# A compression stage's page loads: from three issuing queues to two

## The chip, the cores and the metric

The kernel runs on one core of one Trainium2 chip. The metric is the device time of one execution in microseconds (us). The engines are PE (TensorE; PEld is its weight load), DVE (VectorE), ACT (ScalarE), POOL (GpSimd) and SP (SyncE). SP, ACT and POOL can issue DMAs; ACTq, SPq and POOLq are their sequencers, the parts that issue instructions and wait.

## What is computed

One inference step of a decoder layer, for a prompt of 512 tokens and 8 sample sequences of 4 tokens with a past of 2048. The change lies in one part of the sparse attention, the compression of keys and values. For each sample sequence the raw key and value rows of the past lie in 16 physical pages of 128 tokens, found through `page_table`; overlapping blocks of 32 rows, 16 apart, each become one compressed key and one compressed value:

```python
def compress(rows, pe, w1, b1, w2):
    B, T = rows.shape[:2]
    nc = (T - CMP_LEN) // CMP_STRIDE + 1
    ch = rows[:, :(nc + CMP_RATIO - 1) * CMP_STRIDE].reshape(
        B, nc + CMP_RATIO - 1, CMP_STRIDE, NSA_KV_HEADS, HEAD_DIM)
    blocks = jnp.concatenate([ch[:, r:r + nc] for r in range(CMP_RATIO)], axis=2)
    hid = jax.nn.silu(jnp.einsum('bnlgd,ldf->bngf', blocks + pe[:, None, :], w1) + b1)
    return jnp.einsum('bngf,fd->bngd', hid, w2)
```

The compressed keys are then normalised (`rms_norm` with `kc_norm`).

## The kernel before

`build` runs stages one after the other: `project_inputs`, `rwkv`, `compress`, `prompt_attention`, `sample_attention`, `merge_and_route`, `experts`, `combine`. Between two stages every engine meets at a barrier, so a stage's work, its DMAs too, begins only when the stage before is over. Within a stage each engine has its own program, written by hand, that is carried out strictly in its order; semaphores tie the engines together.

`compress` (lines 927 to 1178) works in rounds r = 0 to 4. Round 0 is the prompt's sequence; rounds 1 to 4 take the sample sequences in pairs, (0,1), (2,3), (4,5), (6,7). Of each round:

- The 16 pages of a sequence, 128 KB each, are loaded from `cmp_pool` to one of five buffers of `raw` (`load_sequence`, line 977). The page number is first read from the SBUF tensor `table` into a register (`value_load`, line 983), then the DMA is issued (line 988). Each call runs a loop of two passes; a pass reads the numbers of half of the call's pages and then issues their DMAs.
- DVE sorts a sequence by position with two copies into `byl` (`by_position`, line 1111, copies on line 1119). It waits until all 16 pages have arrived.
- PE does the first matmul of the round, 256 or more small ones (`first`, line 1013, recorded on line 1027); ACT applies Silu (`hidden`, line 1077, recorded on line 1082); PE does the second matmul (`second`, line 1030, recorded on line 1038); DVE normalises (`normalise`, line 1122) with a square root on ACT in the middle (`root`, line 1085, recorded on line 1088); PE transposes the keys (`turn`, line 1042) and DVE copies them out (`turned`, line 1151).

Who issues the pages of a sequence: SP pages 0 to 5, POOL pages 6 to 11, ACT pages 12 to 15. SP loads the rows of the prompt first; beside that, SP and POOL have nothing else to do in the stage. ACT has: its loads stand in its program between the Silus and the square roots, as follows (lines 1069 to 1103).

```python
load_sequence(act, 0, 12, 4, arrived)
...
load_sequence(act, 1, 12, 4, arrived)
act.wait_ge(bias_out, 1)
hidden(0)
root(0)
for b in range(2, 5):
    load_sequence(act, b, 12, 4, arrived)
load_sequence(act, 5, 12, 4, arrived)
hidden(1)
root(1)
load_sequence(act, 6, 12, 4, arrived)
load_sequence(act, 7, 12, 4, arrived)
```

Where the first `...` stands, ACT waits for the prompt's transposes and makes the four copies into `cols` (line 1074) that `first(0)` reads. PE's program is `first(0)`, `second(0)`, `turn(0)`, `first(1)`, `second(1)`, `first(2)`, `turn(1)`, `second(2)`, `first(3)`, `turn(2)`, `second(3)` and so on. A load into a buffer used before (sequences 5 to 7) waits until the sequence that lay there has been sorted.

Of the kernel before, what the change touches and what calls it, by code (L numbers as in the profile page):

```python
# [17 lines left out]
TPR, NB, TS = 512, 8, 4  # L18
# [9 lines left out]
PAGE, NPAGES, PAST = 128, 16, 2048  # L28
# [898 lines left out]
def compress(nc, io, PS, sem, cst, hold, table, kcT_p, vc_p, kcT_s, vc_s):  # L927


    with ExitStack() as ctx:  # L930
# [14 lines left out]
        kdup = t("c_kdup", [P, 2, 2, HD])  # L945

        rows_in = sem("c_rows_in")
        arrived, arrived_pool = ([sem(f"c_arrived{q}{b}") for b in range(NB)] for q in ("", "_pool"))
        sorted_out = sem("c_sorted")
        tr_mm, tr_out = sem("c_tr_mm"), sem("c_tr_out")  # L950
        bias_out, hid_mm, hid_out = sem("c_bias_out"), sem("c_hid_mm"), sem("c_hid_out")
# [4 lines left out]
        def sequences(r):  # L956

            return 2 if r else 1

        def length(r):  # L960

            return NKC_S if r else NKC_P
# [6 lines left out]
        def hidden_of(r):  # L969

            return hid[r % 2] if r else hid0
# [5 lines left out]
        def load_sequence(eng, b, first, count, landed):  # L977

            if b >= NRAW:
                eng.wait_ge(sorted_out, 2 * (b - NRAW + 1))  # L980
            n = count // 2
            with eng.Fori(0, 2) as i:
                pages = [eng.value_load(table[0:1, bass.ds(n * i + (b * NPAGES + first + j), 1)], min_val=0,
                                        max_val=io["cmp_pool"].shape[0] - 1) for j in range(n)]
                for j, page in enumerate(pages):
                    src = io["cmp_pool"][bass.ds(page, 1)].rearrange("a p k t -> p (a k) t")
                    dst = raw[:, b % NRAW, bass.ds(n * i + (first + j), 1)].rearrange("p a k t -> p (a k) t")
                    eng.dma_start(dst, src).then_inc(landed[b], 16)  # L988

        with nc.Block() as block:  # L990
            @block.sync
            def _(sp):
                sp.dma_start(rows[:], io["kvc"][0:TPR, :].rearrange("(i p) n -> p i n", p=P)).then_inc(rows_in, 16)
                for b in range(NB):
                    load_sequence(sp, b, 0, 6, arrived)

            @block.gpsimd
            def _(pool):
                for b in range(NB):
                    load_sequence(pool, b, 6, 6, arrived_pool)  # L1000

            @block.tensor
            def _(pe):
# [62 lines left out]
            @block.scalar  # L1066
            def _(act):
                A = nc.scalar.activation
                load_sequence(act, 0, 12, 4, arrived)
                act.wait_ge(tr_mm, 1)  # L1070
                for kv in range(2):
                    for a in range(2):
                        src = PS[:, 512 * kv + 16 * a:512 * kv + 16 * (a + NKC_P)].rearrange("p (n l) -> p l n", l=16)
                        last = A(cols[:, kv, 16 * a:16 * a + 16, 0:NKC_P], src, ACT.Copy)
                last.then_inc(tr_out, 1)

                def hidden(r):
                    n = sequences(r) * length(r)
                    act.wait_ge(hid_mm, r + 1)
                    for g in range(2):  # L1080
                        for kv in range(2):
                            A(hidden_of(r)[half[g], kv, 0:n], hidden_ps(r, g)[half[kv], 0:n], ACT.Silu,
                              bias=bias[half[kv], 0:1]).then_inc(hid_out, 1)

                def root(r):
                    n = 2 * sequences(r)
                    act.wait_ge(root_in, r + 1)
                    A(ss[0:length(r), 0:n], ss[0:length(r), 0:n], ACT.Sqrt).then_inc(root_out, 1)

                load_sequence(act, 1, 12, 4, arrived)  # L1090
                act.wait_ge(bias_out, 1)
                hidden(0)
                root(0)
                for b in range(2, 5):
                    load_sequence(act, b, 12, 4, arrived)
                load_sequence(act, 5, 12, 4, arrived)
                hidden(1)
                root(1)
                load_sequence(act, 6, 12, 4, arrived)
                load_sequence(act, 7, 12, 4, arrived)  # L1100
                for r in range(2, NPAIR + 1):
                    hidden(r)
                    root(r)

            @block.vector
            def _(dve):
                link = Chain(dve, dchain)
                V = nc.vector
                V.tensor_copy(cols[:, :, :, NKC_P], pe2).then_inc(tr_out, 1)

                def by_position(b):

                    q = b // 2
                    dve.wait_ge(arrived[b], 16 * 10)
                    dve.wait_ge(arrived_pool[b], 16 * 6)
                    if q >= 2:
                        dve.wait_ge(hid_mm, q)
                    for kv in range(2):
                        V.tensor_copy(byl[:, q % 2, kv, :, b % 2, :].rearrange("p l (a c) -> p l a c", c=8),  # L1119
                                      raw[:, b % NRAW, :, kv, :].rearrange("p a (c l) -> p l a c", l=16)).then_inc(sorted_out, 1)  # L1120

                def normalise(r):
                    nk, nb = length(r), sequences(r)
                    dve.wait_ge(kc_mm, r + 1)
                    if r:
                        dve.wait_ge(kT_mm, r)
                    ps = kc_ps(r)[0:nk, 0:nb * 256].rearrange("p (b k n) -> p b k n", b=nb, k=2)
                    link(V.tensor_copy(kraw[0:nk, 0:nb], ps))
                    dve.sem_inc(kc_out, 1)
                    k = kraw[0:nk, 0:nb, 0, :].rearrange("p b (g d) -> p b g d", g=2)  # L1130
                    q = ksq[0:nk, 0:nb].rearrange("p b (g d) -> p b g d", g=2)
                    s = ss[0:nk, 0:2 * nb]
                    s3 = s.rearrange("p (b g) -> p b g", g=2)
                    link(V.tensor_tensor(q, k, k, ALU.mult))
                    link(V.reduce_sum(s3, q, AX_X))
                    link(V.tensor_scalar(s, s, 1.0 / HD, RMS_EPS, ALU.mult, ALU.add))
                    dve.sem_inc(root_in, 1)
                    dve.wait_ge(root_out, r + 1)
                    link(V.reciprocal(s, s))
                    link(V.tensor_tensor(k, k, s3.unsqueeze(3).to_broadcast([nk, nb, 2, HD]), ALU.mult))  # L1140
                    gb = gain[0:nk].unsqueeze(1).unsqueeze(1).to_broadcast([nk, nb, 2, HD])
                    link(V.tensor_tensor(k, k, gb, ALU.mult))
                    if r == 0:
                        for a in range(2):
                            link(V.tensor_copy(kdup[0:nk, :, a, :], k[:, 0]))
                        link(V.tensor_copy(vc_p[0:nk, :], kraw[0:nk, 0, 1, :]))
                    else:
                        link(V.tensor_copy(vc_s[0:nk, 2 * r - 2:2 * r, :], kraw[0:nk, :, 1, :]))
                    dve.sem_inc(normed, 1)

                def turned(r):
                    nk = length(r)
                    dve.wait_ge(kT_mm, r + 1)
                    if r == 0:
                        link(V.tensor_copy(kcT_p[:], PS[:, 1536:1600].rearrange("p (g n) -> p g n", g=2)[:, :, 0:nk]))
                    else:
                        link(V.tensor_copy(kcT_s[:, 2 * r - 2:2 * r, :],
                                           PS[:, 1536:1792].rearrange("p (b n) -> p b n", b=2)[:, :, 0:nk]))
                    dve.sem_inc(kT_out, 1)

                by_position(0)
                dve.wait_ge(hid_mm, 1)
                for kv, name in enumerate(("b1k", "b1v")):
                    link(V.tensor_tensor(bias[half[kv], 0:1], hidden_ps(0, 0)[half[kv], NKC_P:NKC_P + 1], io["P"](name)[half[kv]],
                                         ALU.add))
                dve.sem_inc(bias_out, 1)
                normalise(0)
                turned(0)
                for b in range(1, 4):
                    by_position(b)  # L1170
                normalise(1)
                for r in range(2, NPAIR + 1):
                    if r < NPAIR:
                        by_position(2 * r)
                        by_position(2 * r + 1)
                    turned(r - 1)
                    normalise(r)
                turned(NPAIR)
# [1303 lines left out]
```

## Time and profile before

| | |
|---|---|
| median of 3 runs | 1819.52 us (1818.88 to 1820.55) |
| the profiled execution's own time | 1820.29 us |
| its span, first to last instruction | 1818.6 us |
| PE busy | 1342.2 us (74%) |
| DVE, ACT, POOL busy | 515.0, 261.3, 194.7 us |
| mean granted TensorE clock | 0.853 |
| compress, from the first load to the last copy | about 592 to 698 us |

The profiled execution took 0.77 us more than the median of the runs. Busy time counts compute and weight loads; register, branch and DMA-issuing instructions of SP and ACT are not busy time, so the work of issuing shows only in the views in order of time, under ACTq and SPq. All DMAs that an engine issues one after another stand there in one row: the row's length runs from the first issue's start to the last issue's end, with the number of issues behind the x.

### The profile page before, as it was taken

The page shows a single profiled execution, that of the slowest core. Times are in us where ns is not written, and L with a number is a line of the kernel's source. Part 1 is how long each engine was busy: PE and PEld are TensorE (multiplying, and loading weights), DVE is VectorE, ACT ScalarE, POOL GpSimd, SP SyncE. Part 2 cuts the span into 40 slices and gives each one's busy share as a digit, 9 for nine tenths or more (in the row PEclk, how much of TensorE's full clock was granted, in tenths as well). Part 3 has the DMA queues.
Part 4 walks back from the last instruction along what each step waited for, and adds up shares of the span by engine and source line. Part 5 has one row for each costly group of instructions (what it writes and reads, how often), then busy time and mean ns, then how long its engine had stood idle before and what let it go on. Part 6 is the DMA issues. An engine that isn't in the chain of part 4 may idle for free. (4 is left out here: it accounts for less than half of the span.)

```text
span 1818.6 us, 26138 instructions
## 1 busy us (share of the span) xinstructions
PE 1342.2 (74%) x10496; PEld 835.6 (46%) x10496; DVE 515.0 (28%) x1010; ACT 261.3 (14%) x534; POOL 194.7 (11%) x253
## 2 busy tenths in 40 slices
PE   6999832588885584885438999991798878788782
PEld 4874411477774463552227888451233323333230
DVE  2003378543326353662330111114011101111013
ACT  1000413011111131541000000110111101101110
POOL 0000242000000420211210000002111111101100
PEclk9999955688878696998668999995898989989896
DMA  6021000300001744343524116111899999999984
GB/s 273 19 95 44 37 11 0 74 3 3 2 3 52 240 145 129 100 145 88 171 103 166 70 70 266 70 56 64 321 406 409 407 406 408 409 415 412 410 346 153
DMA packets 82366, 318.15 MB, mean 175 GB/s; under 512 B 25285, under 2 KB 52966, under 8 KB 67566
## 3 DMA queue, kind: packets, MB, share of 16 engines
q1 hardware_dynamic: 66302, 287.15, 41.1%
q0 software_dynamic: 11344, 25.19, 4.3%
q10 hardware_dynamic: 4608, 4.20, 0.7%
q8 instruction: 84, 1.38, 0.3%
q14 instruction: 28, 0.23, 0.0%
HBM read 302.96 MB, written 25.59 MB: 181 GB/s over the span
## 5 line engine op out<-in xcount | busy, mean ns | idle before, releaser
L1830 PE MATMUL PS<-m_hT,second 128*128 128x272 f32 x512 | 125.2, 398 | 22.6 <-DMA m_wb<-in_w_branch 22.6
L1830 PEld LDWEIGHTS PS<-m_hT,second 128*128 128x128 f32 x512 | 98.9, 193 | 43.6 <-issue 22.8
L2245 DVE TENSOR_TENSOR e_g<-e_g,PS 64x512 f32<-64x512 f32 x32 | 22.1, 690 | 331.1 <-ACT e_g L2211 331.1
L244 PE MATMUL PS<-p_hT,p_w 128*128 128x272 f32 (+2 forms) x448 | 105.7, 399 | 6.1 <-DVE p_hT L300 6.1
L2156 PE MATMUL PS<-first,e_xs 128*64 128x512 f32 x352 | 89.2, 664 | 23.1 <-DMA first<-in_w_exp_up 22.4
L2156 PE MATMUL PS<-second,e_xs 128*64 128x512 f32 x352 | 87.2, 652 | 24.4 <-DMA second<-in_w_exp_up 23.7
L244 PEld LDWEIGHTS PS<-p_hT,p_w 128*128 128x128 f32 (+2 forms) x448 | 84.0, 188 | 27.4 <-issue 6.9
L2156 PE MATMUL PS<-e_w,e_xs 128*64 128x512 f32 x320 | 78.9, 650 | 22.0 <-DMA e_w<-in_w_exp_up 21.9
L251 PE MATMUL PS<-p_w,p_hT 128*128 128x512 f32 (+3 forms) x240 | 88.4, 529 | 0.0
L1847 PE MATMUL PS<-second,m_mT 128*128 128x512 f32 (+1 forms) x160 | 71.2, 605 | 1.9 <-DVE m_mT L1927 1.9
L988 POOL DMA_DIRECT2D c_raw<-in_cmp_pool x48 | 35.8, 748 | 328.5 <-issue 325.4
L2156 PEld LDWEIGHTS PS<-first,e_xs 128*64 128x64 f32 x352 | 30.1, 153 | 81.1 <-issue 80.3
L2156 PEld LDWEIGHTS PS<-second,e_xs 128*64 128x64 f32 x352 | 29.7, 150 | 80.4 <-issue 79.6
L1834 PE MATMUL PS<-m_oT,m_wb 128*128 128x272 f32 x256 | 64.0, 393 | 1.1 <-DMA m_oT<-scratch_ob_dram 1.1
L2146 PE MATMUL PS<-cst,e_xe 64*128 64x64 f32 x256 | 33.5, 272 | 40.5 <-DMA e_xe<-scratch_h_dram,e_toks 40.5
L251 PEld LDWEIGHTS PS<-p_w,p_hT 128*128 128x128 f32 (+1 forms) x240 | 41.3, 174 | 46.9 <-issue 42.2
L1926 DVE TENSOR_TENSOR m_sg<-m_sg,PS 128x544 f32<-128x544 f32 x16 | 11.5, 720 | 180.1 <-ACT m_sg L1894 180.1
L2211 ACT ACTIVATE e_g<-PS 64x512 f32<-64x512 f32 x32 | 18.9, 591 | 300.8 <-PE PS L2156 300.8
L1027 PE MATMUL PS<-c_byl,hold 64*64 64x254 f32 x1024 | 58.9, 389 | 4.2 <-DVE c_byl L1119 4.2
L2099 POOL DMA_INDIRECT e_xe<-scratch_h_dram,e_toks x32 | 30.2, 945 | 285.1 <-PE PS L2146 276.4
L2156 PEld LDWEIGHTS PS<-e_w,e_xs 128*64 128x64 f32 x320 | 27.0, 150 | 73.4 <-issue 73.4
L1301 PE MATMUL PS<-a_diag,a_E 128*128 128x128 f32 x320 | 44.0, 285 | 17.9 <-ACT a_pT L1454 13.0
(489 smaller groups left out, 2186.3 us busy)
## 6 DMA issues: line engine op xcount, KB each, us to landing
first<-in_w_exp_gate SPq DMA_DIRECT2D x11, 2048.0 KB, 28.1
first<-in_w_exp_up SPq DMA_DIRECT2D x11, 2048.0 KB, 31.9
first<-in_w_exp_down SPq DMA_DIRECT2D x11, 2048.0 KB, 23.2
second<-in_w_exp_gate SPq DMA_DIRECT2D x11, 2048.0 KB, 27.5
second<-in_w_exp_up SPq DMA_DIRECT2D x11, 2048.0 KB, 32.0
second<-in_w_exp_down SPq DMA_DIRECT2D x11, 2048.0 KB, 23.3
e_w<-in_w_exp_gate SPq DMA_DIRECT2D x10, 2048.0 KB
e_w<-in_w_exp_up SPq DMA_DIRECT2D x10, 2048.0 KB
```

What stands on the lines that cost most here:

```text
L244: last = nc.tensor.matmul(out[:, n], w[:, s % NW, c, a:a + m], hT[:, c, n * TH:n * TH + TH], start=(c == 0), stop=(c == KC - 1))
L251: last = nc.tensor.matmul(out, hT[:, c, a * P:a * P + m], w[:, s % NW, c, 0:b], start=(c == 0), stop=(c == KC - 1))
L988: eng.dma_start(dst, src).then_inc(landed[b], 16)
L1027: last = M(out, w1[half[g], kv, l, :], rhs, start=(l == 0), stop=(l == 31))
L1301: last = M(psP(g)[:, j * P:j * P + P], E[:, k % 3, g, j * P:j * P + P], diag[:, k % 3, g], start=True, stop=True)
L1830: M(gate_ps(k, n), wg[:, j % 2, k, c, :], hT[:, c, ns], start=(c == 0), stop=(c == KC - 1))
L1834: last = M(gate_ps(2 + k, n), wb[:, j % 2, k, c, :], oT[:, k, c, ns], start=(c == 0), stop=(c == 3))
L1847: last = M(PS[0:rows[i], 512 * (n % 4):512 * (n % 4) + 512], mT[:, c, i * P:i * P + rows[i]], wo[hf][:, c, :], start=(c == 0), stop=(c == ...
L2099: pool.indirect_dma_start(xe[:, b, :], None, io["h2_dram"], bass.IndirectOffsetOnAxis(ap=rows, axis=0), bounds_check=T - 1, oob_is_err=Fal ...
L2146: last = X(psX[:, c, :], xe[:, i, c:D:KC], cst["ident"][0:CAP, 0:CAP])
L2156: last = M(ps, xs[:, b, c, :], w[s][m][:, c * DE:c * DE + DE], start=(c == 0), stop=(c == KC - 1))
L2245: V.tensor_tensor(g[:, b, :], g[:, b, :], psU, ALU.mult).then_inc(h_out, 1)
```

## The change

POOL issues no pages any more. SP issues pages 0 to 7 of each sequence and ACT pages 8 to 15. A pass of the loop handles four pages on both engines (before: three on SP and POOL, two on ACT). Both count on one semaphore per sequence, and `by_position` waits for all 16 pages on that one. The places of ACT's calls in its program stay as they were.

```diff
--- before.py
+++ after.py
@@ -945,7 +945,7 @@
         kdup = t("c_kdup", [P, 2, 2, HD])
 
         rows_in = sem("c_rows_in")
-        arrived, arrived_pool = ([sem(f"c_arrived{q}{b}") for b in range(NB)] for q in ("", "_pool"))
+        arrived = [sem(f"c_arrived{b}") for b in range(NB)]
         sorted_out = sem("c_sorted")
         tr_mm, tr_out = sem("c_tr_mm"), sem("c_tr_out")
         bias_out, hid_mm, hid_out = sem("c_bias_out"), sem("c_hid_mm"), sem("c_hid_out")
@@ -992,12 +992,7 @@
             def _(sp):
                 sp.dma_start(rows[:], io["kvc"][0:TPR, :].rearrange("(i p) n -> p i n", p=P)).then_inc(rows_in, 16)
                 for b in range(NB):
-                    load_sequence(sp, b, 0, 6, arrived)
-
-            @block.gpsimd
-            def _(pool):
-                for b in range(NB):
-                    load_sequence(pool, b, 6, 6, arrived_pool)
+                    load_sequence(sp, b, 0, 8, arrived)
 
             @block.tensor
             def _(pe):
@@ -1066,7 +1061,7 @@
             @block.scalar
             def _(act):
                 A = nc.scalar.activation
-                load_sequence(act, 0, 12, 4, arrived)
+                load_sequence(act, 0, 8, 8, arrived)
                 act.wait_ge(tr_mm, 1)
                 for kv in range(2):
                     for a in range(2):
@@ -1087,17 +1082,17 @@
                     act.wait_ge(root_in, r + 1)
                     A(ss[0:length(r), 0:n], ss[0:length(r), 0:n], ACT.Sqrt).then_inc(root_out, 1)
 
-                load_sequence(act, 1, 12, 4, arrived)
+                load_sequence(act, 1, 8, 8, arrived)
                 act.wait_ge(bias_out, 1)
                 hidden(0)
                 root(0)
                 for b in range(2, 5):
-                    load_sequence(act, b, 12, 4, arrived)
-                load_sequence(act, 5, 12, 4, arrived)
+                    load_sequence(act, b, 8, 8, arrived)
+                load_sequence(act, 5, 8, 8, arrived)
                 hidden(1)
                 root(1)
-                load_sequence(act, 6, 12, 4, arrived)
-                load_sequence(act, 7, 12, 4, arrived)
+                load_sequence(act, 6, 8, 8, arrived)
+                load_sequence(act, 7, 8, 8, arrived)
                 for r in range(2, NPAIR + 1):
                     hidden(r)
                     root(r)
@@ -1111,8 +1106,7 @@
                 def by_position(b):
 
                     q = b // 2
-                    dve.wait_ge(arrived[b], 16 * 10)
-                    dve.wait_ge(arrived_pool[b], 16 * 6)
+                    dve.wait_ge(arrived[b], 16 * NPAGES)
                     if q >= 2:
                         dve.wait_ge(hid_mm, q)
                     for kv in range(2):
```

The first place is on ACT, between the square root of round 0 and the loads of sequences 2 to 5 (L982 is the loop, L983 the page number's read, L988 the issue). Before:

```order
L1088 ACTIVATE c_ss<-c_ss 31x2
L982 UNCONDITIONAL_BRANCH
L982 ISA
L983 TENSOR_LOAD table
L983 ISA x3
L983 TENSOR_LOAD table
L983 ISA x2
L988 ISA
```

Now:

```order
L1083 ACTIVATE c_ss<-c_ss 31x2
L982 UNCONDITIONAL_BRANCH
L982 ISA
L983 TENSOR_LOAD table
L983 ISA x3
L983 TENSOR_LOAD table
L983 ISA x3
L983 TENSOR_LOAD table
L983 ISA x3
L983 TENSOR_LOAD table
L983 ISA x2
L988 ISA
```

Each pass now reads four page numbers where it read two, ahead of its first issue.

The second place is on ACT, the end of sequence 5's load, ahead of the Silu of round 1 (its table load and ACTIVATE). Before:

```order
L988 DMA c_raw<-in_cmp_pool 128x256
L988 ISA
L988 DMA c_raw<-in_cmp_pool 128x256
L982 REGISTER_ALU
L982 COMPARE_AND_BRANCH
L1082 ACT_TABLE_LOAD
L1082 ACTIVATE c_hid<-PS,c_bias 64x254 x4
```

Now:

```order
L988 DMA c_raw<-in_cmp_pool 128x256
L988 ISA
L988 DMA c_raw<-in_cmp_pool 128x256
L988 ISA
L988 DMA c_raw<-in_cmp_pool 128x256
L988 ISA
L988 DMA c_raw<-in_cmp_pool 128x256
L982 REGISTER_ALU
L982 COMPARE_AND_BRANCH
L1077 ACT_TABLE_LOAD
L1077 ACTIVATE c_hid<-PS,c_bias 64x254 x4
```

Two more issues per pass stand ahead of the Silu, and the Silu has kept its place behind the load.

## Rows read from the trace of the kernel before

**Rows 1.** By stretch: window, length, busy PE PEld DVE ACT POOL, PEclk, DMA share, GB/s

```profile
585.92:623.47 37.55, 13.72 (x298) 11.32 (x302) 11.21 (x20) 5.91 (x11) 15.18 (x21) 0.50 0.71 218
623.47:640.54 17.07, 13.60 (x244) 9.09 (x240) 7.48 (x5) 4.39 (x6) 8.88 (x12) 1.00 0.89 287
640.54:643.95 3.41, 3.41 (x36) 2.17 (x40) 2.77 (x8) 0.25 (x2) 1.23 (x3) 0.50 0.53 172
```

**Rows 2.** TensorE in order of time, the stage compress: start, length, line, [idle before <-who ended it]

```profile
620.49 15.38 PE L1027 MATMUL PS<-c_byl,hold 64*64 64x254 f32 x256 [4.22 <-DVE c_byl L1119]
639.34 1.15 PE L1038 MATMUL PS<-hold,c_hid 128*127 128x128 f32 x8 [3.47 <-ACT c_hid L1082]
640.42 15.62 PE L1027 MATMUL PS<-c_byl,hold 64*64 64x254 f32 x256
...
659.20 13.94 PE L1027 MATMUL PS<-c_byl,hold 64*64 64x254 f32 x256
```

**Rows 3.** ScalarE and its queue (ACTq) in order of time, the stage compress, same columns

```profile
594.08 3.53 ACTq L988 DMA_DIRECT2D c_raw<-in_cmp_pool  x4
598.27 2.01 ACT L1074 ACTIVATE c_cols<-PS 128x496 f32<-128x496 f32 x4 [26.27 <-PE PS L1008]
599.85 3.72 ACTq L988 DMA_DIRECT2D c_raw<-in_cmp_pool  x4
...
610.20 1.21 ACT L1082 ACTIVATE c_hidp<-PS,c_bias 64x31 f32<-64x31 f32 x4 [1.19 <-DVEq L1166]
...
615.55 20.33 ACTq L988 DMA_DIRECT2D c_raw<-in_cmp_pool  x16
636.04 1.28 ACT L1082 ACT_TABLE_LOAD   x1 [21.86 <-DVE c_byl L1119]
...
644.11 9.83 ACTq L988 DMA_DIRECT2D c_raw<-in_cmp_pool  x8
654.11 1.28 ACT L1082 ACT_TABLE_LOAD   x1 [11.36 <-issue]
656.11 1.95 ACT L1082 ACTIVATE c_hid<-PS,c_bias 64x254 f32<-64x254 f32 x4 [0.72 <-PE PS L1027]
```

**Rows 4.** Order of time in narrow windows: single issues of ACTq, then of SPq

```profile
616.18 0.35 ACTq L988 DMA_DIRECT2D c_raw<-in_cmp_pool  x1
618.27 0.36 ACTq L988 DMA_DIRECT2D c_raw<-in_cmp_pool  x1
612.77 0.35 SPq L988 DMA_DIRECT2D c_raw<-in_cmp_pool  x1
616.89 0.35 SPq L988 DMA_DIRECT2D c_raw<-in_cmp_pool  x1
754.31 0.35 SPq L924 DMA_DIRECT2D kv<-in_slc_pool  x1
759.71 0.35 SPq L924 DMA_DIRECT2D kv<-in_slc_pool  x1
```

**Rows 5.** Instructions of lines 983 and 988: durations in ns, min/median/max

```profile
L983 ACTq TENSOR_LOAD <-table x32: 274/280/493, 592.5 to 652.2; - x32
...
L988 SPq DMA_DIRECT2D c_raw<-in_cmp_pool x48: 342/343/1135, 595.3 to 660.8; - x48
L988 POOL DMA_DIRECT2D c_raw<-in_cmp_pool x48: 536/538/2256, 595.3 to 660.9; - x48
...
L988 ACTq DMA_DIRECT2D c_raw<-in_cmp_pool x32: 348/358/1023, 594.1 to 653.6; - x32
```

**Rows 6.** DMA issues by line: count, KB each, median us from issue to landing

```profile
c_raw<-in_cmp_pool SPq DMA_DIRECT2D x48, 128.0 KB, 3.1
c_raw<-in_cmp_pool POOLq DMA_DIRECT2D x48, 128.0 KB, 3.5
```

**Rows 7.** VectorE in order of time, the first sorting copies

```profile
606.16 3.69 DVE L1119 COPY c_byl<-c_raw 128x2048 f32<-128x2048 f32 x2 [13.55 <-DMA c_raw<-in_cmp_pool]
...
616.75 3.68 DVE L1119 COPY c_byl<-c_raw 128x2048 f32<-128x2048 f32 x2 [0.22 <-DVE kcT_p L1155]
```

## The prediction

> **What bounds the kernel now.** Stages are parted by barriers, so only the stage `compress` is at issue, and what it loses or gains passes to the end one to one. In it I read three views. First TensorE in order of time [rows 2]: from 620.49 on, the big matmul groups `first(1)` to `first(4)` of 14 to 15.6 us follow each other with idle gaps of a few microseconds; PE sets the pace. Behind `first(r)` stands `second(r)`, and it waits for ACT's Silu: the row at 639.34 shows 3.47 us idle, ended by `c_hid`. PE works in program order, so while `second(r)` waits, `first(r+1)` waits too, though its data are there. Second, ACT in order of time [rows 3]. The reader is to see how little room is left between ACT's page loads and its Silus: the 16 issues that begin at 615.55 last 20.33 us, to 635.88, and the table load of `hidden(1)` starts at 636.04, so the loop's closing costs 0.16 and nothing is free there; `first(1)` had ended at 635.87 [rows 2]. The eight issues from 644.11 end at 653.94, the next table load is at 654.11, and the Silu behind it waited only 0.72 us for PE. Third, the stretches [rows 1]: the DMA engines reach a busy share of 0.89 between 623 and 641, with 0.71 before; the granted clock is 0.50 (the 1.2 GHz level) until 623.47, in a stretch in which PE mostly waits, then 1.00, and 0.50 again for 3.41 us from 640.54, just behind the short gap of `second(1)`.
>
> **What a page costs ACT.** The change gives ACT 64 pages for 32. A pass of two pages takes 618.27 - 615.55 = 2.72 us, and from the first issue of it to the second are 616.18 - 615.55 = 0.63 [rows 3, 4]. So two reads of a page number and the loop take 2.72 - 2 x 0.63 = 1.46. A read is then at most 0.73, a page at most 1.36; the read's TENSOR_LOAD alone is 0.28 and the issue alone 0.36 [rows 5], a page therefore at least 0.64 if everything between were hidden. The nearest row is SP's: its pass of three pages here takes 616.89 - 612.77 = 4.12 us, its pass of four pages in the next stage 759.71 - 754.31 = 5.40 [rows 4], the same loop with one page more: 1.28 a page. For ACT that would leave 2.72 - 2.56 = 0.16 for the loop, exactly the closing seen above, and nothing for its head. I take 1.25. Sequences 0 and 5 have a simpler address: four issues span 3.53 against 3.72 [rows 3], some 0.06 less per page, 0.25 for the four added pages.
>
> The Trainium skill (DMA: Bandwidth & Descriptors, section Latency and other measured facts) gives a floor of some 600 ns for a `tensor_load`. The row shows a median of 280 ns and decides; by the page's figure 32 reads would cost 32 x 0.32 = 10 us more, an estimate of some 1865.
>
> **The sum, along ACT's program.**
> - Loads 0 and 1: eight more pages, 8 x 1.25 - 0.25 = 9.75 us. Free before: the copy into `cols` started at 598.27, the loads were over at 594.08 + 3.53 + 0.16 = 597.77, which is 0.50; the loads of sequence 1 were over at 599.85 + 3.72 + 0.16 = 603.73, and the Silu of round 0 began at 610.20, less its table load of 1.28, which is 5.19 [rows 3]. On the path: 9.75 - 5.69 = 4.1. (`first(0)` waits for the copy and moves by 4.2 us with it, so it ends with ACT's loads, not behind them.)
> - Loads 2 to 5, ahead of `hidden(1)`: sixteen pages, 20.0 - 0.25 = 19.75, nothing free. On the path: 19.75.
> - Loads 6 and 7, ahead of `hidden(2)`: eight pages, 10.0, less the 0.72 that the Silu waited for PE. On the path: 9.3.
> - The clock. `first(3)` now ran at full clock in 13.94 us; `first(2)`, with 3.41 us of the lower level, took 15.62 [rows 1, 2]. Behind the new idle time before `second(2)` (some 11 us) I expect `first(3)` to pay the same 1.7. `first(2)` gets its slow start already and is hidden under loads 6 and 7.
>
> Together 4.1 + 19.75 + 9.3 + 1.7 = 34.8 us. The profiled execution took 1820.3, so 1855.1; it lay 0.8 above the median of the runs, so I forecast **1854**.
>
> **What I cost at nothing.** SP gets 64 issues for 48, 10.8 us a sequence (two passes of 5.40): from about 593 it has issued sequence 1 by some 615 and the last by some 680, plus 3.1 us to land [rows 6]. DVE sorts sequence 1 at 616.75 + 4.1 [rows 7] and the last pair only after `second(2)`, near 697, so ACT covers SP; without that cover SP's 8 x 2.6 = 21 us of added issuing would itself count. POOL's 48 issues leave a queue that nobody else needs in this stage. The transfers are the same 16 MB; issued more slowly, they meet less traffic. DVE's wait for sequence 0 (13.55 us idle until 606.16) ends at about the same time, as SP and ACT both issue its last page near 602 to 603.
>
> **Rivals.**
> 1. *Not slower: the transfers set the pace and issuing hides behind them.* The place is ACT between the root of round 0 and 636.04. ACT spends 22.0 us there on 16 pages; 32 would have to go into the same time, 0.69 us each. Above that price the Silu is late. For it: a DMA share of 0.89 [rows 1], and 3.1 to 3.5 us to land per page against 0.36 to issue one [rows 5, 6]. Against: the reads are ACT's own instructions and stand between the issues. Time: 1819 to 1820. Chance 0.03. The Trainium skill (DMA: Bandwidth & Descriptors, section Issuing engines are not separate DMA queues) says so too: issuing from several engines only saves a sequencer's time, "which is usually small relative to the DMA itself". The trace disagrees here: read and issue together take over a microsecond of a sequencer.
> 2. *Faster: POOL's issues were the late ones.* They take 0.54 us, but up to 2.26 [rows 5], and POOL's pages land 0.4 later than SP's [rows 6]. If sequence 0 came sooner, round 0's Silu could win at most the 1.19 us that it waited for DVE [rows 3]. So 1818.5 at best, still within 0.2%. A gain over 0.2% (3.6 us, about what a measurement of this kernel can tell from no change) has no wait to come from: 0.01.
> 3. *Slower, but by less: reads overlap in a longer pass.* At the bound of 0.64 a page 32 pages cost 20.5; less the 6.4 us free, plus 1.7, gives 15.8, so 1835. SP's longer pass speaks against it. Chance 0.05.
> 4. *Slower by more: two hardware queues disturb each other, or issues stall.* The longest issues took 1.14 on SP and 1.02 on ACT [rows 5]; if one in five of ACT's 64 took 0.7 more, 9 us, so 1863; if each took double, 23 us, so 1877. Only one of ACT's 32 was long. Chance 0.09.
>
> **How the numbers follow.** The forecast has a chance of 0.82. Its own range: a page price of 1.20 to 1.30 moves it by 1.6 either way, the clock by 1.7 either way, up to five long issues add 3.3: 1850 to 1861. For 8 in 10 with the other slower cases I give 1848 to 1863; its lower end is a page price of 1.06. Slower by over 0.2%: 0.82 + 0.05 + 0.09 = 0.96; within: 0.03; faster: 0.01.
>
> **What would show it.** ACT's 32 issues of loads 2 to 5 in one run of some 39 us from about 621, the table load of round 1 near 660 in place of 636, right behind the last issue; PE idle for 23 us before `second(1)`, ended by `c_hid`; the table load of round 2 near 688; `first(3)` near 692; the last copy near 733 in place of 698; all later stages as long as before. The forecast is wrong if PE's wait before `second(1)` stays under 10 us, if that wait is ended by DVE or a DMA and not by ACT, or if passes of four on ACT are well off 5.2 us.

## The result, and the profile after

The changed kernel takes 1854.61 us (median of 4 runs, 1853.06 to 1854.94), the kernel before 1819.2 (4 runs): 1.0197 times as long, with an interval of 1.0181 to 1.0212. The profiled execution took 1854.31 us (span 1852.7), 34.0 more than the profiled one of before.

Part 1 of the page after, busy time by engine. PE, DVE and ACT do the same work as before; POOL has lost the 36 us that its issues showed as busy, and nothing here says why the kernel is slower:

```profile
PE 1342.1 (72%) x10496; PEld 834.1 (45%) x10496; DVE 515.0 (28%) x1010; ACT 261.4 (14%) x534; POOL 158.5 (9%) x205
```

TensorE in order of time, the stage `compress` (columns as in [rows 2]; L1022 is `first`, L1033 is `second`):

```profile
625.38 16.46 PE L1022 MATMUL PS<-c_byl,hold 64*64 64x254 f32 x256 [4.14 <-DVE c_byl L1113]
664.47 2.08 PE L1033 MATMUL PS<-hold,c_hid 128*127 128x128 f32 x8 [22.64 <-ACT c_hid L1077]
666.48 14.70 PE L1022 MATMUL PS<-c_byl,hold 64*64 64x254 f32 x256
...
694.20 2.08 PE L1033 MATMUL PS<-hold,c_hid 128*127 128x128 f32 x8 [12.65 <-ACT c_hid L1077]
696.21 15.19 PE L1022 MATMUL PS<-c_byl,hold 64*64 64x254 f32 x256
```

The answer to [rows 2]: `second(1)` waited 3.47 us for the Silu before and waits 22.64 now; `second(2)` waits 12.65. Both waits are ended by ACT's `c_hid`, and the next `first` begins at once behind them.

ScalarE and its queue in the same stretch:

```profile
595.52 6.98 ACTq L988 DMA_DIRECT2D c_raw<-in_cmp_pool  x8
602.68 2.01 ACT L1069 ACTIVATE c_cols<-PS 128x496 f32<-128x496 f32 x4 [30.46 <-issue]
605.58 8.07 ACTq L988 DMA_DIRECT2D c_raw<-in_cmp_pool  x8
...
615.17 1.20 ACT L1077 ACTIVATE c_hidp<-PS,c_bias 64x31 f32<-64x31 f32 x4
...
621.75 39.26 ACTq L988 DMA_DIRECT2D c_raw<-in_cmp_pool  x32
661.18 1.28 ACT L1077 ACT_TABLE_LOAD   x1 [42.02 <-issue]
...
671.67 19.06 ACTq L988 DMA_DIRECT2D c_raw<-in_cmp_pool  x16
690.90 1.28 ACT L1077 ACT_TABLE_LOAD   x1 [22.10 <-issue]
692.20 1.95 ACT L1077 ACTIVATE c_hid<-PS,c_bias 64x254 f32<-64x254 f32 x4
```

Against [rows 3]: four issues have become eight, 16 have become 32, eight have become 16, each run about twice as long. The table load of round 1 (636.04 before) starts at 661.18, 0.17 us behind the last issue, and that of round 2 (654.11 before) at 690.90. The copy into `cols` now waits for ACT itself ("issue") where it waited for PE before.

Two narrow windows of ACTq show one pass of four pages, from the first issue to the same issue of the next pass:

```profile
643.84 0.36 ACTq L988 DMA_DIRECT2D c_raw<-in_cmp_pool  x1
...
649.02 0.36 ACTq L988 DMA_DIRECT2D c_raw<-in_cmp_pool  x1
```

It takes 5.18 us. The seven passes of this run that are followed by another, read in the same way, take 4.89 to 5.65 us, 5.32 in the mean. The stretches (columns as in [rows 1]):

```profile
586.16:630.53 44.37, 15.72 (x321) 12.38 (x324) 11.23 (x19) 5.91 (x11) 0.00 (x0) 0.50 0.59 177
630.53:644.18 13.65, 11.31 (x212) 7.30 (x204) 4.22 (x3) 0.00 (x0) 0.00 (x0) 1.00 0.70 204
644.18:668.08 23.90, 3.61 (x24) 2.82 (x28) 4.53 (x5) 4.44 (x6) 0.00 (x0) 0.50 0.61 176
...
685.14:698.80 13.66, 4.60 (x32) 3.31 (x36) 1.91 (x6) 4.89 (x8) 0.00 (x0) 0.50 0.23 66
```

PE is busy 3.61 of the 23.90 us from 644.18 and 4.60 of the 13.66 from 685.14, and in both the granted clock is 0.50, the 1.2 GHz level. The DMA share, 0.89 at its highest before, is nowhere above 0.70: the stage has become slower with idler DMA engines.

The stage's end is VectorE's last copy into `kcT_s`; before, and after:

```profile
697.99 0.42 DVE L1157 COPY kcT_s<-PS 128x254 f32<-128x254 f32 x1 [0.83 <-PE PS L1052]
```

```profile
736.27 0.42 DVE L1151 COPY kcT_s<-PS 128x254 f32<-128x254 f32 x1 [0.84 <-PE PS L1047]
```

I measure the stage from DVE's copy into `cols` (592.39 before, 592.61 after) to the end of this one: 106.02 and 144.08 us, 38.06 more. The profiled executions differ by only 34.0. Most of the rest comes back in the attention to the samples, in which nothing was changed. Groups of TensorE there, by line; before (898 to 936 us), and the same work after (935.7 to 970); behind the bars are busy us and mean ns, then idle before:

```profile
L1605 PE MATMUL PS<-s_kv,s_pT 128*32 128x128 f32 x128 | 5.3, 344 | 1.0 <-DVEq L1695 1.0
L1574 PE MATMUL PS<-s_kv,s_Q 128*32 128x512 f32 x32 | 4.9, 760 | 0.0
```

```profile
L1568 PE MATMUL PS<-s_kv,s_Q 128*32 128x512 f32 x32 | 3.8, 619 | 0.0
L1599 PE MATMUL PS<-s_kv,s_pT 128*32 128x128 f32 x128 | 3.7, 273 | 1.2 <-DVEq L1689 1.2
```

The same 32 and 128 matmuls took 760 and 344 ns before, 619 and 273 after; the granted clock of these two windows was 0.66 and 0.72. From the start of ACT's first copy into `a_qT` to that of DVE's second TENSOR_SCALAR into `s_ot` it is 226.66 us before and 223.15 after, 3.5 less, and in the traces of all twelve kernels of this study this stretch lies between 221.9 and 227.4 us, whatever was done to `compress`. So I read the experiments by the stage's length as well as by the time: a few microseconds of the latter are this stretch.

### The profile page after: what moved, and what is told of

Read it like the earlier page. It is cut to its first block and busy times, and to the rows that moved or that the text cites. A ratio compares the mean times of both kernels' runs of the same rounds, so it can differ in the third digit from the quotient of the medians.

```text
span 1852.7 us, 26094 instructions
## 1 busy us (share of the span) xinstructions
PE 1342.1 (72%) x10496; PEld 834.1 (45%) x10496; DVE 515.0 (28%) x1010; ACT 261.4 (14%) x534; POOL 158.5 (9%) x205
## 5 line engine op out<-in xcount | busy, mean ns | idle before, releaser
L2150 PE MATMUL PS<-e_w,e_xs 128*64 128x512 f32 x320 | 79.9, 656 | 22.7 <-DMA e_w<-in_w_exp_up 22.7
L1416 POOL TENSOR_TENSOR a_diag<-cst,a_co 128x256 f32<-128x256 f32 x32 | 19.6, 614 | 549.5 <-DVE a_co L1388 545.9
L1022 PE MATMUL PS<-c_byl,hold 64*64 64x254 f32 x1024 | 60.3, 396 | 4.1 <-DVE c_byl L1113 4.1
L2247 DVE COPY e_ye<-PS 64x512 f32<-64x512 f32 x32 | 21.8, 682 | 123.1 <-PE PS L2168 123.1
```

The source lines that it names most:

```text
L1022: last = M(out, w1[half[g], kv, l, :], rhs, start=(l == 0), stop=(l == 31))
L1416: nc.gpsimd.tensor_tensor(diag[:, k % 3], cst["ident"].unsqueeze(1).to_broadcast([P, 2, P]), co[:, k % 3, :].unsqueeze(2).to_broadcast([P, ...
L2150: last = M(ps, xs[:, b, c, :], w[s][m][:, c * DE:c * DE + DE], start=(c == 0), stop=(c == KC - 1))
L2247: V.tensor_copy(ye[:, b, 0:DE], psY[0]).then_inc(y_out, 1)
```

## The experiments

The theory: **ACT's own instructions for a page, the read of its number, its check and the issue, stand in its program ahead of the Silus.** Rivals: two hardware queues (or 32 more pages in them) are slow in themselves; transfers set the pace; the clock. Each kernel ran beside the kernel before on the same chip; ratios have 95% intervals. "Stage" is the length defined above, in the one profiled execution of each kernel; it is 106.02 in the kernel before.

| kernel | edit of | ratio | interval | median us | stage us |
|---|---|---|---|---|---|
| the change | before | 1.0197 | 1.0181 to 1.0212 | 1854.61 | 144.08 |
| load5_later | the change | 1.0208 | 1.0180 to 1.0236 | 1854.80 | 144.63 |
| loads_between_silus | the change | 1.0166 | 1.0144 to 1.0188 | 1848.42 | 137.59 |
| reads_doubled | before | 1.0075 | 1.0053 to 1.0096 | 1831.80 | 120.66 |
| sp_and_pool | before | 1.0076 | 1.0051 to 1.0100 | 1831.94 | 122.84 |
| one_read_two_queues | the change | 1.0119 | 1.0086 to 1.0152 | 1839.80 | 126.42 |
| unchecked_two_queues | the change | 1.0027 | 1.0011 to 1.0044 | 1822.68 | 113.63 |
| unchecked_placed | the change | 1.0005 | 0.9989 to 1.0021 | 1820.68 | 106.17 |
| unchecked_three_queues | before | 0.9989 | 0.9973 to 1.0004 | 1816.15 | 106.44 |
| early_first | before | 0.9972 | 0.9958 to 0.9985 | 1811.92 | 100.21 |
| early_first_old_reads | before | 0.9993 | 0.9980 to 1.0007 | 1816.97 | 106.13 |

**Is it the place of the loads, or their sum?** First, load 5 moved behind the Silu of round 1:

```diff
-                load_sequence(act, 5, 8, 8, arrived)
                 hidden(1)
                 root(1)
+                load_sequence(act, 5, 8, 8, arrived)
                 load_sequence(act, 6, 8, 8, arrived)
```

> The change, with ACT's load of sequence 5 moved behind the Silu and the root of round 1 (it is needed only for round 3). Theory, ACT's whole program of reads, issues and Silus is the path, so only its sum counts: round 1's Silu comes 10 us earlier, PE's idle time before second(1) falls from 22.6 to about 12.5 us, the idle time before second(2) grows by the same 10, and the time stays where the change has it, 1853 to 1856. Rival, the loss is that one Silu stands behind loads it does not need, and PE sets the pace from there: the 10 us are won, 1843 to 1846.

TensorE in order of time, `second(1)` and `second(2)`:

```profile
654.88 2.08 PE L1033 MATMUL PS<-hold,c_hid 128*127 128x128 f32 x8 [13.74 <-ACT c_hid L1077]
...
694.72 2.08 PE L1033 MATMUL PS<-hold,c_hid 128*127 128x128 f32 x8 [21.79 <-ACT c_hid L1077]
```

The time stayed, as the theory had it. The first wait shrank from 22.64 to 13.74 us and the second grew from 12.65 to 21.79: the eight pages of a sequence moved from one wait to the other, 8.9 to 9.1 us where 10 were expected. Then each Silu got only the loads of its own pair ahead of it:

```diff
-                for b in range(2, 5):
-                    load_sequence(act, b, 8, 8, arrived)
-                load_sequence(act, 5, 8, 8, arrived)
-                hidden(1)
-                root(1)
-                load_sequence(act, 6, 8, 8, arrived)
-                load_sequence(act, 7, 8, 8, arrived)
-                for r in range(2, NPAIR + 1):
+                for r in range(1, NPAIR + 1):
+                    if r < NPAIR:
+                        load_sequence(act, 2 * r, 8, 8, arrived)
+                        load_sequence(act, 2 * r + 1, 8, 8, arrived)
                     hidden(r)
                     root(r)
```

> The change, with ACT's loads spread so that each Silu has only its own pair's loads ahead of it: root(0), loads 2 and 3, Silu and root of round 1, loads 4 and 5, round 2, loads 6 and 7, round 3, round 4. Theory, 64 pages at about 1.25 us are too many for ACT wherever they stand: by the change's own rows first(4) would start near 707 in place of 714.6, so 7 us are won and some 28 over before stay: 1845 to 1850. Rival, the place of the loads in ACT's program is the cause: nearly all is won back, 1820 to 1826.

```profile
645.18 2.08 PE L1033 MATMUL PS<-hold,c_hid 128*127 128x128 f32 x8 [3.00 <-ACT c_hid L1077]
...
673.62 2.07 PE L1033 MATMUL PS<-hold,c_hid 128*127 128x128 f32 x8 [10.02 <-ACT c_hid L1077]
...
705.33 2.07 PE L1033 MATMUL PS<-hold,c_hid 128*127 128x128 f32 x8 [11.90 <-ACT c_hid L1077]
```

Now three waits, of 3.00, 10.02 and 11.90 us, and still 31.6 us more stage than before. Neither placement saved the change. That no other would is argued and not shown: 64 pages at 1.23 us are 79 us of ACT's program, wherever they stand.

**Is it the reads?** In the kernel before, with its three queues, its 32 pages on ACT and its transfers, ACT reads each page number twice:

```diff
+                if eng is nc.scalar:
+                    for j in range(n):
+                        eng.value_load(table[0:1, bass.ds(n * i + (b * NPAGES + first + j), 1)], min_val=0,
+                                       max_val=io["cmp_pool"].shape[0] - 1)
```

> The kernel before, three queues, with each page number that ACT reads read a second time; no page changes its queue. 32 more reads of about 0.6 us. Theory, a sequencer's reads are half of a page's price and lie on the path: 9.7 us ahead of round 1's Silu, 4.9 less the 0.7 free ahead of round 2's, nothing in the room ahead of round 0's, and up to 1.7 for the clock: 1832 to 1836. Rival, the loss comes from the issues on the hardware queues or from the transfers: 1818 to 1821.

ScalarE's queue, and TensorE, in order of time:

```profile
615.35 28.22 ACTq L992 DMA_DIRECT2D c_raw<-in_cmp_pool  x16
643.73 1.28 ACT L1086 ACT_TABLE_LOAD   x1 [30.82 <-issue]
```

```profile
647.02 2.08 PE L1042 MATMUL PS<-hold,c_hid 128*127 128x128 f32 x8 [10.98 <-ACT c_hid L1086]
```

The 16 issues of [rows 3] last 28.22 us for 20.33. The run begins behind the first pass's reads, so 14 of the 16 added reads lie in it: 7.89 / 14 = 0.56 us each, its check included. Without one page more on ACT, `second(1)` waits 10.98 us for a late Silu, as in the change. The time is 0.2 us under the theory's range and 11 us above the rival's.

**Or the two queues?** SP and POOL with eight pages each, ACT with none:

```diff
-                    load_sequence(sp, b, 0, 6, arrived)
+                    load_sequence(sp, b, 0, 8, arrived)
...
-                    load_sequence(pool, b, 6, 6, arrived_pool)
+                    load_sequence(pool, b, 8, 8, arrived_pool)
...
-                load_sequence(act, 0, 12, 4, arrived)
...
-                load_sequence(act, 1, 12, 4, arrived)
...
-                for b in range(2, 5):
-                    load_sequence(act, b, 12, 4, arrived)
-                load_sequence(act, 5, 12, 4, arrived)
...
-                load_sequence(act, 6, 12, 4, arrived)
-                load_sequence(act, 7, 12, 4, arrived)
...
```

> Two queues again, eight pages each, but SP (0 to 7) and POOL (8 to 15), and none on ACT. Theory, what counts is that ACT's Silus stand behind the issues: here no Silu waits for an issue; the pages come later than before (about 11 us a sequence), so DVE's sorting ends first(4)'s wait some 11 us later than before, and PE's waits are ended by DVE and the DMA, not by ACT: 1828 to 1835. Rival, two queues for three cost the same whoever issues: 1852 to 1857. Rival, the transfers set the pace: 1818 to 1822.

The table of waits (waiting engine and line, what ended the waits: us in all, times, longest), 590 to 714 us; and SP's issues in order of time:

```profile
DVE c_byl L1112 <- DMA c_raw<-in_cmp_pool: 53.0, 8, 15.2
...
PE PS L1027 <- DVE c_byl L1112: 12.3, 4, 4.3
...
PE PS L1038 <- ACT c_hid L1081: 7.2, 4, 2.1
```

```profile
594.84 87.02 SPq L988 DMA_DIRECT2D c_raw<-in_cmp_pool  x64
```

All 128 pages go through two queues here, and the kernel is 22.7 us faster than the change (1.0076 times the kernel before for 1.0197): the number of queues alone does not make the loss. What it still loses is a wait of another kind. No Silu is late (7.2 us in four waits; the same row of before has 8.6), but DVE waits 53.0 us for pages (20.9 before), and each `first` for DVE. SP issues its 64 pages in 87.02 us, 21.8 for a pair of sequences; PE's round took 17.1 before, from `first(3)` at 659.20 to `first(4)` at 676.28. This is the cover that the prediction spoke of: SP's added issuing counts once ACT is not later still. POOL is hardly ahead of it: its 64 issues take as long, and in seven of the eight sequences its last page lands only 0.15 to 0.5 us before SP's.

**A cheaper read.** In the change, one TENSOR_LOAD fetches the four numbers of a pass; then also without the check at run time that a number lies within the pool (the computation is the same):

```diff
-                pages = [eng.value_load(table[0:1, bass.ds(n * i + (b * NPAGES + first + j), 1)], min_val=0,
-                                        max_val=io["cmp_pool"].shape[0] - 1) for j in range(n)]
+                _, pages = nc.values_load_multi_w_load_instructions(
+                    table[0:1, bass.ds(n * i + (b * NPAGES + first), n)], engines=[eng.engine], min_val=0,
+                    max_val=io["cmp_pool"].shape[0] - 1)
```

> The change, with the four page numbers of a pass read by one TENSOR_LOAD into four registers instead of four loads, the bounds check of each number kept. A page should cost ACT some 0.96 us for 1.25, 0.29 less. Theory, the loss is 64 pages' price on ACT's path: 48 of them stand ahead of the Silus of rounds 1 and 2, where nothing is free, 14 us back, and 4 more ahead of round 0's: 1832 to 1840. Rival, the loss lies in the issues themselves on two hardware queues: 1851 to 1856.

```diff
-                    max_val=io["cmp_pool"].shape[0] - 1)
+                    max_val=io["cmp_pool"].shape[0] - 1,
+                    skip_runtime_bounds_check_because="the page table holds numbers of the pool's own pages")
```

> The same with the check of the page numbers left out too, so that a pass reads with one TENSOR_LOAD and nothing else: a page should cost ACT about 0.79 us, near the 0.69 at which 32 pages fit ahead of round 1's Silu. Theory: some 3 us late at round 1's Silu, 3.5 at round 2's, 1 for the clock: 1819 to 1826, with two queues for three. Rival, the queues or the transfers: 1851 to 1856, or, where the pages now come faster than the DMA engines move them, PE's waits ended by a DMA.

ScalarE's queue of the first, then of the second:

```profile
616.10 30.80 ACTq L989 DMA_DIRECT2D c_raw<-in_cmp_pool  x32
```

```profile
614.06 25.39 ACTq L990 DMA_DIRECT2D c_raw<-in_cmp_pool  x32
```

`second(1)` of the first, then of the second:

```profile
650.37 2.08 PE L1034 MATMUL PS<-hold,c_hid 128*127 128x128 f32 x8 [12.98 <-ACT c_hid L1078]
```

```profile
642.91 2.08 PE L1035 MATMUL PS<-hold,c_hid 128*127 128x128 f32 x8 [7.60 <-ACT c_hid L1079]
```

The 32 issues that last 39.26 us in the change last 30.80 and 25.39: 1.23, 0.96 and 0.79 us a page, with the same pages on the same two queues. (These prices are the run's length over its 32 pages; the reads of the first pass lie ahead of it. The mean pass makes 1.33, 1.03 and 0.84.) The stage's excess over before falls with them, from 38.06 to 20.4 and 7.6 us. So most of what the change costs, 30 of 38 us, is the price of the reads and checks and not the two queues. The edit makes SP's reads cheaper too, but the wait of `second(1)`, 22.64 us in the change, 12.98 and 7.60 here, is ended by ACT each time. (The time of one_read_two_queues came at the upper end of what was expected; its attention stretch was 227.4 us, the longest of all.)

**Both at once.** With the cheap read, load 5 goes behind round 1 and load 7 behind round 2:

```diff
                 for b in range(2, 5):
                     load_sequence(act, b, 8, 8, arrived)
-                load_sequence(act, 5, 8, 8, arrived)
                 hidden(1)
                 root(1)
+                load_sequence(act, 5, 8, 8, arrived)
                 load_sequence(act, 6, 8, 8, arrived)
+                hidden(2)
+                root(2)
                 load_sequence(act, 7, 8, 8, arrived)
-                for r in range(2, NPAIR + 1):
+                for r in range(3, NPAIR + 1):
```

> The same again, with ACT's load of sequence 5 moved behind round 1's Silu and root and that of sequence 7 behind round 2's, so that three, two and one loads (19, 13 and 6 us) stand in the three windows of some 22, 12 and 12 us. Theory: no Silu waits for an issue by more than 1 us: 1815 to 1821, the time of the kernel before with two queues. Rival: as for the run before.

```profile
638.71 1.15 PE L1035 MATMUL PS<-hold,c_hid 128*127 128x128 f32 x8 [2.08 <-ACT c_hid L1079]
...
657.54 1.28 PE L1035 MATMUL PS<-hold,c_hid 128*127 128x128 f32 x8 [3.44 <-ACT c_hid L1079]
```

`second(1)` waits 2.08 us, less than the 3.47 of before. `second(2)` waits 3.44 us for 1.70 before, so round 2's Silu is still 1.7 us late, more than the 1 us that was expected at most. The stage takes 106.17 us: POOL's queue can be given up within what is measurable (the interval holds 1), if the read is cheap and the loads are spread behind the Silus.

**Is there anything to win?** The cheap read in the kernel before, three queues:

> The kernel before with its three queues and the cheap read of the page numbers (one TENSOR_LOAD a pass, no check). Theory: in it no Silu waited for issues but by 0.2 us, so cheaper pages win only what stands in the path at the start, up to 1.2 us of round 0's Silu: 1815 to 1820, not to be told from before. Rival, issuing holds the kernel before up as well: 1805 to 1813.

Its interval holds 1: ACT's closing gap of 0.16 us was tight, but cheaper issuing alone wins nothing that can be told. So the next kernel lets PE begin the pairs earlier. Cheap reads and three queues; PE runs `first(1)` right behind `first(0)`, DVE sorts sequences 1 to 3 ahead of the normalising of round 0, ACT takes the root of round 0 behind the Silu of round 1, and the transposes of round 0 get a PSUM place of their own. The core of the edit:

```diff
                 first(0)
+                first(1)
                 second(0)
-                turn(0)
-                for r in range(1, NPAIR + 1):
+                second(1)
+                for r in range(2, NPAIR + 1):
                     first(r)
-                    if r >= 2:
-                        turn(r - 1)
+                    if r == 2:
+                        turn(0)
+                    turn(r - 1)
                     second(r)
...
                 hidden(0)
-                root(0)
-                for b in range(2, 5):
+                for b in range(2, 6):
                     load_sequence(act, b, 12, 4, arrived)
-                load_sequence(act, 5, 12, 4, arrived)
                 hidden(1)
+                root(0)
                 root(1)
...
-                normalise(0)
-                turned(0)
                 for b in range(1, 4):
                     by_position(b)
+                normalise(0)
                 normalise(1)
```

> Three queues with the cheap read (one TENSOR_LOAD a pass, no check), and the order at the start of the stage changed: PE does first(1) right behind first(0), with second(0) and turn(0) after it; DVE sorts sequences 1 to 3 ahead of normalise(0); ACT loads sequences 2 to 5 behind the Silu of round 0 and takes root(0) behind the Silu of round 1; turn(0) gets a PSUM bank of its own. Theory, with cheap pages sequences 1 to 3 lie ready by some 606, 619 and 623, so first(1) can begin near 613 in place of 620 and first(2) near 632 in place of 640: 8 to 9 us faster than with the cheap read alone, 1804 to 1811. Rival, the pages come too late for it or DVE's sorting takes PE's place as the bound: 1813 to 1820.

The same order with the old reads:

> The same order at the start of the stage, with the page numbers read one by one as in the kernel before. Theory, the order alone wins little, since POOL's last pages of sequence 1 land only near 617 and those of sequence 3 near 631: 1813 to 1820. Rival, the order was the loss: 1804 to 1811, as with the cheap read.

TensorE of early_first; then VectorE's sorting copies of early_first, and of early_first_old_reads:

```profile
612.27 16.62 PE L1029 MATMUL PS<-c_byl,hold 64*64 64x254 f32 x256 [5.48 <-DVE c_byl L1123]
```

```profile
616.92 3.76 DVE L1123 COPY c_byl<-c_raw 128x2048 f32<-128x2048 f32 x2 [4.70 <-DMA c_raw<-in_cmp_pool]
```

```profile
613.63 3.68 DVE L1121 COPY c_byl<-c_raw 128x2048 f32<-128x2048 f32 x2 [4.31 <-DMA c_raw<-in_cmp_pool]
622.03 3.75 DVE L1121 COPY c_byl<-c_raw 128x2048 f32<-128x2048 f32 x2 [4.72 <-DMA c_raw<-in_cmp_pool]
630.79 3.76 DVE L1121 COPY c_byl<-c_raw 128x2048 f32<-128x2048 f32 x2 [5.01 <-DMA c_raw<-in_cmp_pool]
```

With cheap reads `first(1)` starts at 612.27 for 620.49 [rows 2] and the stage is 5.8 us shorter. That is less than the 8 to 9 expected, and the time lies just above the range: DVE, now early, waits 4.70 us for sequence 2, whose last page to land is one of ACT's. With the old reads each sequence is 4.31 to 5.01 us late, `first(1)` starts at 617.36 in place of 612.27, and nothing is left of the gain (stage 106.13). So early_first beats both the kernel before, 0.9972 (0.9958 to 0.9985), and the change; the cheap read alone, or the order alone, cannot be told from before. That it needs the cheap read shows beside the same order with old reads on the same chip, 1811.92 against 1816.97 us. That it needs the order shows in the stage alone, 100.21 against 106.44 us in one execution each: the intervals of early_first and unchecked_three_queues overlap.

## Why the prediction was right

The time lies 0.6 us above the forecast, inside the range, and it came by the mechanism that was named. By its steps, from the rows above against [rows 2, 3]:

| step | predicted us | measured us | how |
|---|---|---|---|
| loads 0 and 1 | 4.1 | 4.97 | Silu of round 0, 610.20 to 615.17 |
| loads 2 to 5 | 19.75 | 20.17 | table load, 636.04 to 661.18, less 4.97 |
| loads 6 and 7 | 9.3 | 10.0 | Silu of round 2, 656.11 to 692.20, less 25.14, less 0.93 of `second(1)` |
| clock | 1.7 | 3.1 | `first(3)` 15.19 for 13.94; `second(1)` and `second(2)` 2.08 for 1.15 each |
| sum | 34.8 | 38.3 | last copy, 697.99 to 736.27 |

- **The price of a page was right**: a pass of four at 1.25 a page and 0.16 for its closing gives 5.16 us; it measured 5.18, and 32 pages ran 39.26 where "some 39" stood. That pass has no slow issue in it; the mean pass of the run took 5.32. The trace of before had no pass of four on ACT; that SP's longer pass stands for ACT's was the choice that carried the sum, and the pass of 5.18 us bears it out. That reading is nearly half of the price is shown from both sides: a read added costs 0.56 us (reads_doubled), and reads and checks left out give back 0.44 of 1.23 (unchecked_two_queues).
- **Mis-sized: the terms of loads 0, 1, 6 and 7**, by 0.9 and 0.7. Their prices left out long issues, which stood only in the range. In loads 0 and 1 one of ACT's took 0.95 us where most take 0.35, and the stage began 0.22 later by DVE's copy into `cols`; in loads 6 and 7 one took 1.14 and one 0.63, and the mean pass was 5.62 us for 5.16, though one issue of before had taken 1.02 there too.
- **Mis-sized: the clock, by 1.4.** The prediction let only `first(3)` pay. But the eight matmuls of `second` behind a long wait run at the lower level too: 2.08 us for 1.15, twice.
- **An error on the other side hid this.** The steps together were 3.5 us too small, and the profiled execution got 3.5 us back in the attention to the samples, at a higher granted clock (0.72 for 0.66 in the windows above) that no step had foreseen. That the time came within 0.6 us of the forecast is luck; that it came into the range is not.
- **Covered, as said**: SP's pages (the last is issued at 680.7, and the last pair is sorted behind `second(2)` at 694.20) and POOL's 48 issues cost nothing, DVE's wait for sequence 0 is 13.6 us as before, the later stages as a whole did not get longer.
- **The rivals.** Rival 1 (transfers set the pace) falls with unchecked_two_queues: the same pages in the same queues, 32 us of time less. It named 0.69 us a page as the price above which the Silu is late, and at 0.79 with no other edit the Silus are indeed still late, by 7.6 us of stage. Rival 2 (faster) falls with the time: round 0's Silu came 4.97 us later and not up to 1.19 sooner. Rival 3 (reads overlap) falls with the pass of 5.18. Of rival 4, stalled issues were there, but few: the median issue on ACT stayed at 354 ns, and pages landed sooner, not later:

Instructions of lines 983 and 988 (ns, min/median/max) and the landing (us, median), to be read against [rows 5, 6]:

```profile
L983 ACTq TENSOR_LOAD <-table x64: 273/277/494, 592.7 to 687.8; - x64
...
L988 ACTq DMA_DIRECT2D c_raw<-in_cmp_pool x64: 348/354/1137, 595.5 to 690.4; - x64
...
L988 SPq DMA_DIRECT2D c_raw<-in_cmp_pool x64: 342/342/1181, 596.2 to 680.7; - x64
```

```profile
c_raw<-in_cmp_pool ACTq DMA_DIRECT2D x64, 128.0 KB, 2.3
c_raw<-in_cmp_pool SPq DMA_DIRECT2D x64, 128.0 KB, 2.5
```

The sentence of the Trainium skill (DMA: Bandwidth & Descriptors, section Issuing engines are not separate DMA queues) that the sequencer's time is usually small beside the DMA's does not describe these rows: 1.23 us of ACT for a page that lands in 2.3, and that time is in ACT's own program, in which the Silus stand behind 64 pages.

## What to carry to other kernels

A DMA issue with an address from memory is work of the issuing engine: count read, check and issue per transfer (here 1.23 us, 0.79 in the cheapest form tried), multiply, and compare it with the room ahead of that engine's next compute instruction that another engine waits for. Give such loops to engines without compute on the path, or split a run of them around that instruction. When a queue is to be given up, lower the price of an issue first: then, with the loads spread behind the compute that others wait for, giving it up cost nothing measurable here, and the same saving let PE start earlier, which the order alone did not.

## What was unexpected of the hardware

- A DMA lands later where issuing is denser: 128 KB pages took 2.3 and 2.5 us (ACT, SP) in the change, 2.9 with one read for four, 3.5 and 3.4 unchecked, 4.1 to 4.5 unchecked on three queues; before, 3.1 on SP and 3.5 on POOL [rows 6]. In these medians, part of what faster issuing gains is lost again in flight; why was not tried.
- POOL's issues take 0.54 us and now and then 2.26 [rows 5]. In sp_and_pool all 14 that take over 1.6 us lie under DVE's sorting copies, as do all eight that take over 1.2 us in the kernel before:

```profile
617.64 4.12 POOL L988 DMA_DIRECT2D c_raw<-in_cmp_pool  x3 [0.17 <-issue]
622.57 0.54 POOL L988 DMA_DIRECT2D c_raw<-in_cmp_pool  x1 [0.81 <-issue]
```

  Three issues last 4.12 us from 617.64, while DVE's copies run from 617.44 for 3.67; behind them one takes 0.54. The Trainium skill (DMA: Bandwidth & Descriptors, section SWDGE vs HWDGE vs iDMA) says that descriptors of GpSimd's DMAs are written to memory in SBUF from which VectorE, in its 2-port performance mode, locks GpSimd out, and that SP's and ACT's never go that way. POOL's rows agree, but no row shows the mode of a copy, and no run here took DVE's copies away to prove it.
- In `first(0)` PE stopped ahead of its last 23 matmuls without waiting for anything that the profile shows: not at all in the kernels before and after, 0.26 us in one_read_two_queues, 0.60 in unchecked_two_queues, 0.84 in unchecked_placed, 1.73 in unchecked_three_queues, 1.27 in early_first. It is longest where pages are issued fastest; its cause was not tried and stays open.
